# A two-layer hybrid backbone step on one core: half pieces first, conditioning in column halves, sums of squares on VectorE

**Trace summary.** The page is one execution under the profiler, slowest core; times in us unless marked ns, Lnnn a source line. Parts: engine busy times, 40 slices in busy tenths (PEclk is TensorE's granted clock), DMA queues, the critical chain, the costliest instruction groups (busy, mean ns, idle before and its releaser), DMA issues.

```text
span 1550.2 us, 22488 instructions
## 1 busy us (share of the span) xinstructions
PE 1460.9 (94%) x9117; PEld 1357.5 (88%) x9117; DVE 768.6 (50%) x978; ACT 594.6 (38%) x779; POOL 747.5 (48%) x324
## 2 busy tenths in 40 slices
PE   5889899999998999999988998999999989999997
PEld 2778898898997999999978888898989979999996
DVE  3369975994674111120054799489747341221002
ACT  2363344444633332332224533444445333333221
POOL 0645343443465555555545444334435655555551
PEclk9899999999999999999999999999999999999999
DMA  8746232332443454563315633243326333343331
GB/s 324 247 136 214 74 107 76 109 96 88 152 165 100 163 177 164 182 210 123 125 45 190 216 123 92 72 116 96 96 71 214 124 96 123 124 134 124 123 123 55
DMA packets 161264, 208.67 MB, mean 135 GB/s; under 512 B 9228, under 2 KB 135176, under 8 KB 161160
## 3 DMA queue, kind: packets, MB, share of 16 engines
q1 hardware_dynamic: 161160, 207.22, 41.7%
HBM read 204.05 MB, written 3.15 MB: 134 GB/s over the span
## 4 chain that ended last, share of the span: by engine, by line
PE 72%; DVE 14%; ACT 6%; DMA 3%; issue 2%; POOL 1%; SPq 1%; DVEq 0%; ACTq 0%; POOLq 0%
PE ps L683 20%; PE ps L685 19%; PE ps L684 19%; DVE conv_acc L1513 2%; PE ps L626 2%; DVE xr L1487 2%; ACT w_hi L1137 1%; PE ps L641 1%; DMA w_raw<-in_w_in_dram 1%; DVE gates L1781 1%; DMA mod_late<-in_w_mod_dram 1%; PE ps L727 1%; PE ps L728 1%; PE ps L729 1%; ACT gates L1377 1%
## 5 line engine op out<-in xcount | busy, mean ns | idle before, releaser
L580 POOL TENSOR_TENSOR w_lo<-w_raw,w_hi 128x1024 fp32r<-128x1024 f32 x288 | 714.0, 2481 | 738.5 <-ACT w_hi L1137 574.6
L683 PE MATMUL ps<-h_hi,w_hi 128*128 128x384 f32 x1600 | 555.2, 347 | 24.8 <-POOL h_lo L588 20.7
L685 PE MATMUL ps<-h_hi,w_lo 128*128 128x384 f32 x1600 | 540.3, 338 | 0.0
L684 PE MATMUL ps<-h_lo,w_hi 128*128 128x384 f32 x1600 | 540.2, 338 | 0.0
L1137 ACT ACTIVATE w_hi<-w_raw 128x1024 fp32r<-128x1024 f32 x200 | 211.2, 1057 | 461.6 <-PE ps L685 292.8
L683 PEld LDWEIGHTS ps<-h_hi,w_hi 128*128 128x128 f32 x1600 | 304.1, 190 | 50.3 <-issue 28.9
L684 PEld LDWEIGHTS ps<-h_lo,w_hi 128*128 128x128 f32 x1600 | 304.5, 190 | 1.7
L685 PEld LDWEIGHTS ps<-h_hi,w_lo 128*128 128x128 f32 x1600 | 304.2, 190 | 0.0
L1513 DVE SCALAR_TENSOR_TENSOR conv_acc<-conv_in,cw,conv_acc 128x399 f32<-128x399 f32 x240 | 189.6, 851 | 1.7
L1403 ACT ACTIVATE w_hi<-w_raw 128x1024 fp32r<-128x1024 f32 x88 | 93.3, 1060 | 244.6 <-PE ps L685 233.6
L1803 DVE TENSOR_TENSOR sq<-sq,ps 128x768 f32<-128x768 f32 x22 | 21.0, 954 | 273.6 <-PE ps L685 273.6
(11 more groups left out here) (239 smaller groups left out, 1737.4 us busy)
## 6 DMA issues: line engine op xcount, KB each, us to landing
w_raw<-in_w_in_dram SPq DMA_DIRECT2D x112, 512.0 KB, 3.6
w_raw<-in_w_ffn_in_dram SPq DMA_DIRECT2D x88, 512.0 KB, 3.5
mod_late<-in_w_mod_dram SPq DMA_DIRECT2D x64, 512.0 KB, 5.5
w_raw<-in_w_ffn_out_dram SPq DMA_DIRECT2D x44, 512.0 KB, 3.7
mod_early<-in_w_mod_dram SPq DMA_DIRECT2D x32, 512.0 KB, 4.7
w_raw<-in_w_branch_dram SPq DMA_DIRECT2D x24, 512.0 KB, 3.4
w_raw<-in_w_out_dram SPq DMA_DIRECT2D x16, 512.0 KB, 3.3
out_dram<-stage SPq DMA_DIRECT2D x6, 256.0 KB, 2.3
```

Source lines behind the costliest of these rows:

```text
L580: nc.gpsimd.tensor_tensor(m["w_lo"][:, n % SPL], m["w_raw"][:, n % RAW], m["w_hi"][:, n % SPL].bitcast(F32), ALU.subtract).then_inc(lo_rea ...
L683: mm(out, hi[:, at:at + P], rhs[0][:, k, :], start=start, stop=False)
L684: mm(out, hi[:, at:at + P], rhs[1][:, k, :], start=False, stop=False)
L685: ins = mm(out, lo[:, at:at + P], rhs[0][:, k, :], start=False, stop=stop)
```

**Timings so far.**

- median time: 1551.16 us
- profiled execution, its own time: 1552.03 us
- its span: 1550.2 us
- mean granted TensorE clock: 0.982
- TensorE busy: 1460.9 us, 94%
- VectorE busy: 768.6 us, 50%
- ScalarE busy: 594.6 us, 38%
- GpSimd busy: 747.5 us, 48%
- chain of waits, share of TensorE: 72%
- chain of waits, share of VectorE: 14%
- TensorE idle for h_lo from GpSimd: 20.7 us in 20 waits

**Computes.**

```python
mod = (silu(cond) @ w_mod + b_mod)                     # six vectors of 1024
sh1, sc1, g1, sh2, sc2, g2 = split(mod, 6)
h = rmsnorm(x, norm1_g) * (1.0 + sc1) + sh1
gq, gk, gv, gg, glr, cu, dq, dk, dv, gates = split(h @ w_in, SPLITS)
o_gla  = gla_branch(...)      # gated linear attention, decay = log_sigmoid(glr @ w_a2 + b_a) / 16
o_conv = silu(layernorm(depthwise_conv31(a * sigmoid(gate)) + b))
o_diff = diff_attention(...)  # softmax(q1 k1) - lam * softmax(q2 k2), rmsnorm
merged = ga * (o_gla @ wb1) + gb * (o_conv @ wb2) + gc * (o_diff @ wb3)
x = x + g1 * (merged @ w_out)
h2 = rmsnorm(x, norm2_g) * (1.0 + sc2) + sh2
x = x + g2 * ((silu(a) * b) @ w_ffn_out)               # a, b = split(h2 @ w_ffn_in, 2)
```

**Change tried.** The w_in pieces of the first chunks run in the order (0, first half), (2, first), (1, first), (1, second), (0, second), (2, second), and the first feed-forward pair in the same manner. The conditioning of layer 0 for shift and scale is loaded in column halves: a load holds the first (then the second) 512 columns of both vectors. The norm has a new form: VectorE makes t = x * eff * rstd, ScalarE adds the shift and rounds to h_hi, VectorE makes h_lo from t, the shift and h_hi; GpSimd makes w_lo alone, for narrow pieces only the columns used. VectorE adds the squares of the first four tiles before TensorE sums them, and adds the four tiles of the convolution, and their squares, so that each is one sum on TensorE. The decay's logarithm, its subtraction and its running sum go per direction, and twelve scans become two with a restart mask. Taps, loads and turns are placed anew.

```diff
-PAIR_OF = [c % 2 for c in range(27)] + [0, 0]
+IN_PIECES = [(0, 0), (2, 0), (1, 0), (1, 1), (0, 1), (2, 1)] + [(c, half) for c in range(3, len(IN_CHUNKS)) for half in range(2)]
+DONE = [IN_PIECES.index((c, 1)) + 1 for c in range(len(IN_CHUNKS))]
+FFN_IN = ((0, 0), (1, 0), (0, 1), (1, 1))
+PAIR_OF = [1, None] + [c % 2 for c in range(2, 27)] + [0, 0]
...
+DECAY_AT = 5
-GATE_LOAD = [1, 2, 3, 5, 6, 7, 8, 9]
-GATE_AT = [0, 1, 2, 4, 5, 6, 6, 8]
-EARLY_LOAD = [4, 5, 6, 7, 8, 14, 14, 15, 15, 16, 16, 17, 17, 20, 20, 21]
-EARLY_AT = [10, 10, 11, 11, 12, 12, 13, 13, 16, 16, 17, 17, 17, 18, 19, 19]
-TURN_AT = [9, 15, 21]
-TAKE_ACT = [11, 16, 23]
-PUT_ACT = [13, 19, 25]
-CACHE_KEYS_AT = 21
+SECOND_LOAD = [1, 1, 1, 1, 1, 1, 2, 2]
+SECOND_AT = [-1, -1, -1, -1, -1, 0, 0, 0]
+GATE_LOAD = [4, 5, 5, 5, 6, 7, 8, 8]
+GATE_AT = [4, 6, 6, 6, 6, 7, 7, 8]
...
+EVACUATE_ACT = {7: (K_LR,), 8: (K_GQ, K_GK)}
 DECAY_ACT = 8
-SELF_ACT = 12
+SELF_ACT = 8
...
-LEVEL_TAPS = [1, 6, 8, 7, 7, 8, 7]
-STATE_TAPS = 11
-OUT_TAPS = [0, 6, 5, 3]
-MAX_TAPS = [1, 2, 0, 2, 2, 3, 1, 2, 0, 2, 2, 1]
-WEIGHT_TAPS = [0, 5, 6, 0, 6, 3, 2, 6, 6, 2, 6, 8]
+LEVEL_TAPS = [1, 4, 8, 7, 5, 5, 7]
+STATE_TAPS = 15
+OUT_TAPS = [4, 6, 5, 0]
+MAX_TAPS = [1, 2, 2, 0, 2, 3, 1, 2, 0, 4, 5, 1]
+WEIGHT_TAPS = [2, 5, 3, 0, 6, 3, 2, 6, 6, 2, 6, 8]
...
-    over("xr", [P, KD, T], gla)
+    acc = own("conv_acc", [P, CT, AW])
+    over("masks_in", [P, LEVELS, P], acc)
+    over("restart", [P, 2 * NT * (P + 1)], acc)
...
+                if paired(layer, vec):
+                    dst = dst.rearrange("p (v n) -> p v n", v=2)
+                    src = w_mod[layer, P * k:P * k + P, 0:2 * D].rearrange("p (v h n) -> p v h n", v=2, h=2)[:, :, vec, :]
...
-                    col, width = IN_CHUNKS[s // 2]
-                    half = s % 2
+                    chunk, half = IN_PIECES[s]
+                    col, width = IN_CHUNKS[chunk]
...
+                    for k in range(KD):
+                        if l == 0 and SECOND_LOAD[k] == s:
+                            mod_late(late_at[0, 1, k])
...
-                        half, part = j % 2, j // 2
+                        part, half = FFN_IN[j] if i == 0 else (j // 2, j % 2)
...
             def low(n):
                 pool.wait_ge(raw_full[n % RAW].sem, 16 * (n // RAW + 1))
                 pool.wait_ge(hi_ready.sem, n + 1 + RAW)
-                nc.gpsimd.tensor_tensor(m["w_lo"][:, n % SPL], m["w_raw"][:, n % RAW], m["w_hi"][:, n % SPL].bitcast(F32),
-                                        ALU.subtract).then_inc(lo_ready.sem, 1)
-
-            def h_low(l, which):
-                for k in range(KD):
-                    if which == 0 and k == 6:
-                        low(l * PIECES + RAW)
-                    pool.wait_ge(*h_hi_ready.at(l, KD * which + k + 1))
-                    nc.gpsimd.tensor_tensor(m["h_lo"][:, k, :], m["xr"][:, k, :], m["h_hi"][:, k, :].bitcast(F32),
-                                            ALU.subtract).then_inc(h_lo_ready.sem, 1)
-
-            for l in range(DEPTH):
-                for s in range(PIECES):
-                    if s == RAW:
-                        h_low(l, 0)
-                    if s == FI0 + SPL:
-                        h_low(l, 1)
-                    if s != RAW:
-                        low(l * PIECES + s)
+                cols = slice(0, columns(n % PIECES))
+                nc.gpsimd.tensor_tensor(m["w_lo"][:, n % SPL, cols], m["w_raw"][:, n % RAW, cols],
+                                        m["w_hi"][:, n % SPL, cols].bitcast(F32), ALU.subtract).then_inc(lo_ready.sem, 1)
+
+            for n in range(DEPTH * PIECES):
+                low(n)
...
             def square_sum(layer, norm, k):
 
-                pe.wait_ge(*sq_ready.at(layer, k + 1 if norm else k + 1 - KD))
-                mm(ps[:, 4 * norm, 0:T], ones[:], m["sq"][:, k % 2, :], start=k == 0, stop=k == KD - 1
-                   ).then_inc(sq_used.sem, 1)
+
+                if k == 3:
+                    pe.wait_ge(*sq_sum.at(layer, 3 if norm else 0))
+                else:
+                    pe.wait_ge(*sq_ready.at(layer, k + 1 if norm else k + 1 - KD))
+                mm(ps[:, 4 * norm, 0:T], ones[:], m["t"][:, 0, :] if k == 3 else m["sq"][:, k % 2, :], start=k == 3,
+                   stop=k == KD - 1).then_inc(sq_used.sem, 1)
...
                 def conv_mean():
-                    pe.wait_ge(*tap.at(l, TAPS * CT))
+                    pe.wait_ge(*conv_sum.at(l, CT - 1))
                     pe.wait_ge(*evacuated(l, 25))
-                    for ct in range(CT):
-                        ins = mm(ps[:, 2, 0:AW], ones[:], m["conv_acc"][:, ct, :], start=ct == 0, stop=ct == CT - 1)
-                    ins.then_inc(mean_done.sem, 1)
+                    mm(ps[:, 2, 0:AW], ones[:], m["t"][:].rearrange("p a b -> p (a b)")[:, 0:AW], start=True, stop=True
+                       ).then_inc(mean_done.sem, 1)
 
                 def conv_var():
-                    for ct in range(CT):
-                        pe.wait_ge(*csq.at(l, ct + 1))
-                        mm(ps[:, 3, 0:AW], ones[:], m["t"][:].rearrange("p a b -> p (a b)")[:, 0:AW], start=ct == 0,
-                           stop=ct == CT - 1).then_inc(csq_used.sem, 1)
+                    pe.wait_ge(*csq_sum.at(l, CT - 1))
+                    mm(ps[:, 3, 0:AW], ones[:], m["sq"][:].rearrange("p a b -> p (a b)")[:, 0:AW], start=True, stop=True
+                       ).then_inc(csq_used.sem, 1)
 
                 for s in range(N_IN):
                     chunk_piece(s)
+                    for k in range(KD):
+                        if l == 0 and SECOND_AT[k] == s:
+                            mod_mm(0, 1, k)
+                            if k == KD - 1:
+                                mod_turn(0, 1)
...
-                n = k + 1 if norm else k + 1 - KD
-                act.wait_ge(*x_ready.at(layer, KD + n))
-                if n - 2 + KD >= 1:
-                    act.wait_ge(*sq_used.at(layer, n - 2))
-                fn(m["sq"][:, k % 2, :], m["x"][:, k, :], ACT.Square).then_inc(sq_ready.sem, 1)
+                act.wait_ge(*x_ready.at(layer, KD + k + 1 if norm else k + 1))
+                if 3 <= k < 6:
+                    act.wait_ge(*sq_sum.at(layer, k - 2 if norm else k - 5))
+                if k >= 6:
+                    act.wait_ge(*sq_used.at(layer, k - 4 if norm else k - 9))
+                fn(m["sq"][:, k % 2, :] if k else m["t"][:, 0, :], m["x"][:, k, :], ACT.Square).then_inc(sq_ready.sem, 1)
...
-                        fn(m["h_hi"][:, k, :], m["xr"][:, k, :], ACT.Copy).then_inc(h_hi_ready.sem, 1)
+                        for j, cols in enumerate((slice(0, TP), slice(TP, T))):
+                            fn(m["h_hi"][:, k, cols], m["t"][:, k % 2, cols], ACT.Identity,
+                               bias=m["mod"][:, 24 * which + k, j:j + 1]).then_inc(h_hi_ready.sem, 1)
...
+                high(0)
                 if l == 0:
                     inverse_rms(0)
-                for s in range(RAW):
-                    high(s)
+                    h_high(0, range(2))
+                high(1)
                 if l:
                     for k in range(4, KD):
                         square(l, 0, k)
                     inverse_rms(0)
-                h_high(0, range(4))
+                h_high(0, range(0 if l else 2, 4))
                 high(2)
+                high(3)
                 h_high(0, range(4, KD))
-                high(3)
...
-                        f0 = m["fac0"][:].rearrange("p a b c d -> p (a b c d)")
                         act.wait_ge(*z_done.at(l, 1))
-                        for i in range(4):
-                            fn(m["fac0"][:, i // 2, i % 2, :, :], ps[:, 4:7, P * i:P * i + P], ACT.Abs,
-                               bias=m["prm"][:, R_BA + i:R_BA + i + 1]).then_inc(za.sem, 1)
-                        for i in range(4):
-                            fn(m["fac1"][:, i // 2, i % 2, :, :], ps[:, 4:7, P * i:P * i + P], ACT.Identity,
-                               bias=m["prm"][:, R_BA + i:R_BA + i + 1]).then_inc(zb.sem, 1)
-                        act.wait_ge(*za.at(l, 4))
-                        fn(f0, f0, ACT.Exp, scale=-1.0).then_inc(za.sem, 1)
-                        act.wait_ge(*za.at(l, 5))
-                        fn(f0, f0, ACT.Ln, bias=m["one"][:]).then_inc(za.sem, 1)
+                        for d in range(2):
+                            for i in (2 * d, 2 * d + 1):
+                                fn(m["fac0"][:, d, i % 2, :, :], ps[:, 4:7, P * i:P * i + P], ACT.Abs,
+                                   bias=m["prm"][:, R_BA + i:R_BA + i + 1]).then_inc(za.sem, 1)
+                            for i in (2 * d, 2 * d + 1):
+                                fn(m["fac1"][:, d, i % 2, :, :], ps[:, 4:7, P * i:P * i + P], ACT.Identity,
+                                   bias=m["prm"][:, R_BA + i:R_BA + i + 1]).then_inc(zb.sem, 1)
```

(172 more changed lines are left out.)

117 lines of the change are left out of this document (66 added, 51 removed).

**Estimate beforehand.** TensorE was taken as the bound, busy for 1460.9 of 1550.2 us. Less work, an earlier start, later norms and lighter levels summed to 45 us; with 8 us given back, the forecast was 1514 us, range 1499 to 1529 us.

**After the run.** New time over old: 0.9659, so faster.

The changed kernel takes 1499.12 us (median of four executions, 1497.14 to 1501.11), beside 1551.78 us for the kernel before in the same comparison. The ratio is 0.9659, with a 95% interval of 0.9644 to 0.9674: 53 us, or 3.4%, faster. The low end of the forecast range was 1499 us: the median stands right at it, and the ratio applied to the 1551.16 us that the forecast started from gives 1498.3 us, just under it. The profiled execution has a span of 1499.3 us.

What follows compares the result with a forecast made beforehand.

Steps and rivals of the forecast that it cites:

- the term for the levels: VectorE's chain in the levels gets lighter by seven taps: 3 us won.
- the 8 us given back: Taken off the 45 us sum for loads pressing on each other near the start and waits moving elsewhere: 8 us.
- the term for the convolution's sums: Convolution on TensorE: six mean and six variance sums dropped, and most of 4.1 us of waits for squares: 12 us.
- the start: Before TensorE's first h_lo at 42.3 us: with column halves, half the conditioning is enough for the first four tiles: 12 us.
- the entry to layer 1: TensorE's idle time from 800 to 850 us: half-first order should give 6 us.
- each feed-forward part: TensorE's entry to each feed-forward part: half-first order should give 2 us each.
- The 20 us of products: At the start: three half pieces, about 20 us of matmuls, cover the other half of the conditioning.
- The square sums: Norms on TensorE: three of eight square sums dropped per norm, 12 after the start: 8 us.
- The other side: VectorE takes over 3 us per tile where TensorE needs 2, stalling it at norms: 1556 us; slower had chance 0.04.

**Why the prediction was right and wrong.**

The forecast was 1514 us (1499 to 1529), faster; the kernel takes 1499.12 us, a ratio of 0.9659. The direction and the main mechanisms held, the size was 15 us short, and that has three places: the term for the levels was too small, the 8 us given back were taken off on top, and the term for the convolution's sums was too large and hid part of both.

**The main cause of the outcome.** TensorE bounds the kernel (busy for 95% of the span), and it has less to wait for and less to do. The largest part is its entry into each norm. With the half-first piece orders, the column halves of the conditioning, and the norm's new form (h_lo on VectorE, not GpSimd) all put back, the kernel lost 22.2 us (1521.35 us), and the waits for h_lo rose from 7.1 to 24.5 us. Second come the sums taken from TensorE: put back, they cost 15.7 us (1513.71 us). Third is the place of two copies on ScalarE: with the gla keys copied out of PSUM after the decay's logarithms and one more piece, not before, and the first level's copy at its old place, the kernel lost 7.8 us (1507.03 us). The three add up to 45.7 of 53 us; each is known to about 5 us, and that they add was not tried, as all three were never put back at once. The rest (decay and scan per direction, taps placed anew, narrow weight pieces, later loads) was not run alone.

**The levels: the step that failed.** The levels are the chain of the gated linear attention in each layer's first part, worked by VectorE, ScalarE and TensorE in turn. The prediction had 3 us here, for seven convolution taps fewer in VectorE's chain, and it put two parts of the change at nothing without a reason. One is the placement of the two ScalarE copies that open the first level. In the trace of the kernel before, TensorE waited 7.7 us for ScalarE's gqk copy, and the 96 products behind it took 17.2 us (10.9 us after). That placement alone measured 7.8 us. The other is the decay and its running sum per direction, where VectorE's scans fell from 17.9 to 11.5 us of busy time; it was not run alone. By subtraction the parts not run alone, the lighter taps among them, hold some 7 us. So 3 us stand against some 15 us, of which 7.8 us are measured directly; how the other 7 us share stays open.

**The give-back of 8 us.** It was taken off for loads that press on each other and for waits that move elsewhere. The waits did appear: TensorE's wait for the turned conditioning (mod_sum) rose from 6.5 to 13.5 us, since its copy on ScalarE comes after an exponential that waited 5.5 and 8.2 us for VectorE, and the convolution's waits rose from 4.1 to 7.2 us. But the measured worths of the parts are net of such waits and still add up to 45.7 us. Without the give-back the forecast would have been 1506 us. The 7 us from there to 1499 us are the levels' shortfall less what the convolution's sums had too much.

**Entries: right in total, wrong in their shares.** The prediction had 12 us for the start, 6 for the entry to layer 1, and 2 for each feed-forward part, 22 us; the three parts together measured 22.2 us. That the totals agree so closely is partly luck, for the shares were told wrongly. It gave the column halves 12 us; put back alone, they cost no more than the noise (1499.88 us), though the hole at 30 to 40 us and the lower clock returned (granted 0.69, and 0.63 at 40 to 50 us). TensorE's first product on h came 11.1 us earlier in the changed kernel, but only 6.0 us of that went away with the halves. By the traces, most of the other 5 us was a collision of VectorE with GpSimd that the prediction did not see: two small operations that took 2.37 and 2.25 us beside GpSimd, and whose four successors take 0.17 us each. The 20 us of products that were to cover the second half were also too many: three half pieces are 60 products that start 0.17 us apart, some 10 us (an estimate from the trace), as the prediction added up durations that overlap. The orders alone were worth 6.8 us and the norm's form 7.1 us, each to about 5 or 6 us.

**The sums: 20 us predicted, 15.7 measured.** The step for the convolution failed. It had 12 us, from 0.7 and 0.9 us for each sum dropped and the waits of 4.1 us gone. TensorE's time in them did fall by 8.5 us. But the waits did not go: TensorE now waits 4.7 us for VectorE's total and 2.5 us for its squares, 7.2 us in all. After the wait the granted clock dropped: 0.97 over 350 to 400 us and over 1050 to 1100 us, where the run with the sums on TensorE had 1.00 in both. What remains is 2.3 us. The square sums had 8 us, for those after the start, and brought some 13 us: by the events of the traces 8.4 us at the norms after the start, as predicted, and 4.1 us in layer 0's head, which the prediction did not count. TensorE is busy for 11.2 us less in them.

**The other side.** It said that VectorE's operations would last as long as its 256-column one beside GpSimd, 1.01 us, so that a tile takes over 3 us. In the mean they took 0.49 and 0.55 us, and a tile's four operations 1.8 us. The old length came from GpSimd working on h_lo at the same time: in the kernel before, the same 256-column operation took 0.41 us for the first tile, with GpSimd idle, and 1.08 us for the second, beside it, and with the old form put back it was 0.99 us again. The change took away that cause together with the work. GpSimd's w_lo is still there: at 31.6 us two of the new operations took 2.9 us beside it, in place of 0.75 us.

**What to carry to other kernels.**

Look at every wait of the engine that bounds, and at the duration of the work right behind it: waits of 3.0 and 4.7 us were each followed by products at the half clock, and both went away with two copies placed earlier on another engine. Moving sums from the bounding engine to another one wins only where the other is done in time; for the square sums it was, for the convolution's it was not. Parts that fill the same hole must be judged together: one of them put back alone cost nothing that could be measured, three together cost 22 us. And before adding up what parts bring, look for the next wait that takes some of it back: in four of the six kernels with a part put back, the wait for the turned conditioning was 2.4 to 4.8 us shorter than in the changed kernel.

**What the runs showed of the hardware.**

A small operation of VectorE can last as long as GpSimd's beside it. From the timeline of the kernel before (start us, us, engine, line, operation):

```profile
36.27 4.64 POOL L580 TENSOR_TENSOR w_lo<-w_raw,w_hi 128x1024 fp32r<-128x1024 f32 x2 [35.82 <-ACT w_hi L1137]
36.29 2.37 DVE L1525 TENSOR_TENSOR mod<-mod_sum,prm 128x32 f32<-128x32 f32 x1
38.69 2.25 DVE L1530 SCALAR_TENSOR_TENSOR eff<-mod,prm 128x16 f32<-128x16 f32 x1
```

Two operations on 32 and 16 elements take 2.37 and 2.25 us, each until one of GpSimd's two subtractions ends (2.3 us each). In layer 1 of the same kernel, with no GpSimd operation running, the same two take 0.19 and 0.18 us. It also explains the convolution's wait, in the timeline of the changed kernel:

```profile
342.94 5.24 POOL L609 TENSOR_TENSOR w_lo<-w_raw,w_hi 128x1024 fp32r<-128x1024 f32 x2 [6.71 <-ACT w_hi L1161]
343.31 2.64 DVE L1825 SCALAR_TENSOR_TENSOR prob<-prob,mx 128x384 f32<-128x384 f32 x1
...
345.98 2.63 DVE L1780 TENSOR_TENSOR t<-conv_acc 128x399 f32<-128x399 f32 x1
...
348.64 1.18 DVE L1782 TENSOR_TENSOR t<-t,conv_acc 128x399 f32<-128x399 f32 x2
...
349.88 1.08 PE L950 MATMUL ps<-t,ones 128*128 128x399 f32 x2 [2.36 <-DVE t L1782]
```

The first add of the total takes 2.63 us beside GpSimd and the next two 0.58 us each. The 2.05 us over is most of TensorE's wait of 2.36 us. The Trainium skill's page "SBUF — State Buffer", in its section "SBUF: two separate sides", says that the port pair shared by VectorE and GpSimd is an exclusive lock, not a split of bandwidth, and names VectorE operations with two inputs in SBUF, beside a GpSimd operation that reads SBUF, among those that take it. These traces agree, with 2.37 us in place of 0.19 us.

The granted clock fell with waits of TensorE. In 30 to 40 and 40 to 50 us of the kernel before it was 0.61 and 0.53, with gaps of 0.5 to 0.7 us between the loads and then a wait of 7.4 us; in the changed kernel, with such gaps but without the long wait, it was 1.00 in both. In 130 to 140 us of the changed kernel it was 0.66, with the wait of 5.4 us for mod_sum. The products on gqk took 0.408 us in the mean behind waits of 2.3 and 5.1 us, and 0.284 us without them.
